# Meta-token values for two value blocks at a time, and transposed keys for two heads at a time, in a two-layer encoder trunk

## The chip, the cores and the metric

The kernel runs on one core of a Trainium2 chip. The metric is the time of one execution on the device in microseconds (us). Lower is better.

## What is computed

528 positions (16 learned meta tokens, then 512 frames) of width 1024 pass through two layers. Layer 0 mixes by convolution and trailing pools, layer 1 by a chunk-causal gated linear attention (GLA); each is followed by a squared-ReLU MLP of width 4096, and a final RMSNorm ends the whole. Only the projections and the recurrence of the GLA matter here:

```
z = h @ w_in
q, k, v, g, r = jnp.split(z, split_at, axis=-1)          # 512, 512, 1024, 1024, 16 columns
k_dec = kc * jnp.exp(total[:, :, :, None, :] - cum)      # keys, decayed to the chunk's end
def step(state, inp):
    q_i, k_i, v_i, tot_i = inp
    state = jnp.exp(tot_i)[..., None] * state + jnp.einsum("bhck,bhcv->bhkv", k_i, v_i)
    o_i = jnp.einsum("bhck,bhkv->bhcv", q_i, state)
```

There are 4 heads (128 key channels, 256 value channels each). The 16 meta tokens are the first chunk; 8 chunks of 64 frames follow. `k_i` and `v_i` enter the state update with the tokens as the contracted index, so the kernel needs values and keys with the tokens on the partitions.

## The kernel before

Activations lie with channels on the partitions (`u_hi`, `u_lo`: 8 tiles of 128 channels by 528 tokens). Every weight block of 1024 x 256 is loaded by SyncE (SP) into one of two buffers of `raw`, split into a rounded half `w_hi` by ScalarE (ACT, `split_hi`, L522) and a rest `w_lo` by VectorE (DVE, `split_lo`, L529), and each product on TensorE (PE) is three passes over these halves. All results go to a ring of four accumulators in PSUM (`ps`, NS = 4). `plan_slots` gives each result its place in one long order, and PE's `start_slot(n)` waits until result n - 4 has been read out. The order of work on every engine is written out by hand; each engine takes its own list strictly in turn, and `filled` (PE has finished a result) and `evacuated` (a reader has emptied it) are the semaphores between them.

Values. `project_v(b, t)` makes the values of block b (256 columns, four blocks) for the frames of tile t (four tiles of 128), with `u` as the stationary operand (`v_tile`, L2122). For t = TT it makes those of the meta tokens (L2153): 8 products in full fp32 with a stationary operand of 32 columns, `um`, which go to four strips of 32 output partitions, and which read the block's weights from `raw` itself. They come as 16 instructions. Before, they are done block by block: after tile 2 in block 0, after the gates of heads 0 and 1 in block 1, first of all in blocks 2 and 3. The load of block b + 2 into `raw` waits until the meta values of block b have been made (`reusable`). ACT reads the values out (L1016 for frames, L1019 for the meta tokens).

Keys. `project_k(hd)` makes one head's keys with channels on the partitions, DVE multiplies them by their decay into one of two halves of `relu` (L1633) and of `km` (L1638), and `flip_k(hd)` turns them on PE by 5 transposes in fp32 (L1892), four for the frames and one for the meta tokens. ACT copies the turned keys to `k_tok` and `k_meta` (`evac_kt`, L1081 and L1083). Before the DVE work of head hd >= 2 there is a wait for the transposes of head hd - 2. PE's order is k0, k1, flip 0, k2, flip 1, k3, flip 2, q0, flip 3, q1, `meta_kv`, q2, and so on. `meta_kv` (L2202) makes the first state from the meta tokens' keys and values; it waits until the turned keys of all four heads have been copied:

```
for hd in range(HEADS):
    evacuated(pe, SLOT["kt", hd])
```

ACT's order in this stretch is: for each head, `split_hi(2 * B_K + hd + 4)`, which makes the half block of weights for q of head hd, followed by the copies of the head before; then the copies of head 3; then four `split_hi(2 * B_Q + hd + 4)`, which make the first four half blocks for the output gate g. A half block of weights goes where the one four half blocks before lay, so each of these first waits until that one has been used up (`half_free`): the half for q of head hd until k of head hd is filled, the half g0 until q0 is filled, g1 until q1, g2 until q2, g3 until q3.

Of the kernel before, what the change touches and what calls it, by code (L numbers as in the profile page):

```python
# [34 lines left out]
HEADS = 4  # L35
# [11 lines left out]
TT = SEQ // P  # L47
# [31 lines left out]
B_K, B_Q, B_G = B_V + 4, B_V + 6, B_V + 8  # L79
# [30 lines left out]
def plan_slots():  # L110

    order = [("gain",)] + [("x", i) for i in range(KD // 2)]
    for c in range(CT):
        order += [("glu", 2 * c)] + [("vec",)] * (c == 0)
        order += [("glu", 2 * c + 1)] + [("quad",)] * (c == 1) + [("h", c)]
    order += [("conv", 2)] + [("p", g) for g in range(PG)]
    order += [("mix", 0), ("mix", 1), ("conv", 3), ("mix", 2), ("mix", 3)]
    order += [("outp", k) for k in range(OUT_MEAN)] + [("mean",)]
    order += [("outp", k) for k in range(OUT_MEAN, OUT_VAR)] + [("var",)]
    order += [("outp", k) for k in range(OUT_VAR, KD)] + [("outc", k) for k in range(KD)]  # L120
    slot = {}

    def add(names):
        for n in names:
            slot[n] = len(slot)

    def ffn(layer, norm):
        for fb in range(FBLK):
            last = layer == 1 and fb == FBLK - 1
            for i in range(2 * KD - (2 if last else 0)):  # L130
                yield ("ffn", layer, fb, i)
                if fb == 0 and i == 0:
                    yield ("stat", norm)
                if last and i == KD + 3:
                    yield ("y", 0)
        if layer == 1:

            yield from (("y", 1), ("end", 0, KD - 2), ("y", 2), ("end", 0, KD - 1), ("y", KD - 2, 0),
                        ("end", 1, KD - 2), ("tstat", 4, 0), ("y", KD - 1, 0), ("end", 1, KD - 1),
                        ("y", KD - 2, 1), ("tstat", 4, 1), ("y", KD - 1, 1))  # L140

    add(order)
    add(ffn(0, 1))
    add([("r",), ("v", 0, 0), ("tstat", 2), ("stat", 2), ("v", 0, 1), ("v", 0, 2), ("v", 0, TT), ("v", 0, 3),
         ("gate", 0), ("gate", 1), ("v", 1, TT), ("v", 1, 0), ("gate", 2), ("gate", 3)])
    add(("v", 1, t) for t in range(1, TT))
    for b in range(2, 4):
        add([("v", b, TT)] + [("v", b, t) for t in range(TT)])
    for h in range(HEADS):
        add([("k", h)] + ([("kt", h - 1)] if h else []))  # L150
    add([("q", 0), ("kt", HEADS - 1), ("q", 1), ("kv", 0), ("q", 2), ("kv", 1), ("kv", 2), ("q", 3),
         ("o", 0), ("g", 0), ("kv", 3), ("kv", 4)])
    for i in range(1, KD - 2):

        late = i // 2 < WIDE_NORMS
        add([("hn", i // 2)] * (i % 2 and not late) + [("g", i)] + [("hn", i // 2)] * (i % 2 and late)
            + [("o", i // 2), ("kv", i + 3), ("kv", i + 4)] * (i % 2 == 0)
            + [("hb", i // 2)] * (i % 2 and not late))
    add([("o", TT - 1), ("g", KD - 2), ("hn", TT - 1), ("hb", TT - 1), ("g", KD - 1)])
    add(("out1", k) for k in range(KD))  # L160
    add(ffn(1, 3))
    return slot


SLOT = plan_slots()


# [34 lines left out]
def raw_count(b):  # L202

    return 16 * (b // 2 + 1 + min(b // 2 + 1, B_POOL // 2) - (b % 2 == 0))


def build_trunk(nc, x, meta_tokens, mix_norm_g, ffn_norm_g, ffn_w1, ffn_w2, cp_w_in, cp_conv_w,
                cp_conv_b, cp_ln_g, cp_ln_b, cp_pool_w, cp_pool_scale, cp_w_out, gla_w_in,
                gla_gate_w2, gla_gate_b, gla_head_g, gla_w_out, final_norm_g, out):
    with ExitStack() as ctx:  # L210
        def sb(name, shape, dt=F32, stack=ctx):
            return stack.enter_context(nc.sbuf_tensor(name, shape, dt))
# [7 lines left out]
        h = sb("h", [P, KD, TOK])  # L220
# [67 lines left out]
        with ExitStack() as gla:  # L288
# [12 lines left out]
            gate = sb("gate", [P, KD, SEQ], F32, gla)  # L301
# [14 lines left out]
        q = decay[:, :, META:]  # L316
# [144 lines left out]
        def w_view(t, n):  # L461

            b, j = divmod(n, 2)
            if B_OUTP <= b < B_F0 or B_V <= b < B_K:
                return half_view(t, n)
            if b == B_F1 + 8 * FBLK - 1 and j == 0:
                return t[:, 0, 0:KD * P].rearrange("p (k n) -> p k n", k=KD)
            return t[:, b % 2, KD * P * j:KD * P * (j + 1)].rearrange("p (k n) -> p k n", k=KD)
# [45 lines left out]
        def split_hi(n):  # L514

            act = nc.scalar
            if n == 0:
                act.wait_ge(first_loaded, 16)
            else:
                act.wait_ge(raw_loaded[n // 2 % 2], raw_count(n // 2))  # L520
            half_free(act, n)
            act.activation(w_view(w_hi, n), half_view(raw, n), ACT.Copy).then_inc(w_hi_ready, 1)  # L522
# [211 lines left out]
        def _(act):  # L734
# [275 lines left out]
            def evac_v(b, t):  # L1010

                cols = slice(256 * b, 256 * (b + 1))
                n = SLOT["v", b, t]
                filled(act, n)
                if t < TT:
                    act.activation(v_tok[:, t, cols], ps[:, n % NS, 0:256], ACT.Copy,  # L1016
                                   scale=rstd_tok[:, t:t + 1]).then_inc(evac[n % NS], 1)
                else:
                    act.activation(v_meta[:, cols], ps[:, n % NS, 0:256], ACT.Copy)\  # L1019
                       .then_inc(evac[n % NS], 1)  # L1020

            def evac_block(b):
                for t in (TT, *range(TT)):
                    evac_v(b, t)

            def gate_abs(hd):
# [5 lines left out]
            def split_v(b):  # L1032
                for j in range(2):
                    split_hi(2 * (B_V + b) + 4 + j)
# [12 lines left out]
               .then_inc(r_parts_ready, 1)  # L1047
            evac_v(0, 2)
            evac_v(0, TT)
            evac_v(0, 3)  # L1050
            gate_abs(0)
            gate_abs(1)
            evac_v(1, TT)
            split_v(0)
            evac_v(1, 0)
            gate_abs(2)
# [5 lines left out]
            for t in range(1, TT):  # L1062
                evac_v(1, t)
            split_v(1)
            evac_block(2)
            split_v(2)

# [8 lines left out]
            def evac_kt(hd):  # L1076

                n = SLOT["kt", hd]
                filled(act, n)
                cols = slice(HK * hd, HK * (hd + 1))  # L1080
                act.activation(k_tok[:, :, cols], ps[:, n % NS, 0:SEQ].rearrange("p (j d) -> p j d", d=HK),  # L1081
                               ACT.Copy)
                act.activation(k_meta[:, cols], ps[:, n % NS, BANK:BANK + HK], ACT.Copy)\  # L1083
                   .then_inc(evac[n % NS], 1)

            for hd in range(HEADS):
                split_hi(2 * B_K + hd + 4)
                if hd:
                    evac_kt(hd - 1)
            evac_kt(HEADS - 1)  # L1090
            for hd in range(HEADS):
                split_hi(2 * B_Q + hd + 4)

            def evac_o(j):
# [90 lines left out]
            t = 3 * KD + KD - 2  # L1185
# [632 lines left out]
        def _(pe):  # L1818
# [320 lines left out]
            def project_v(b, t):  # L2139

                n = SLOT["v", b, t]
                start_slot(n)
                if t < TT:
                    pe.wait_ge(w_lo_ready, GROUPS[B_V + b + 1])
                    for k in range(KD):
                        v_tile(b, t, k)
                    return
                pe.wait_ge(um_ready, 1)
                pe.wait_ge(raw_loaded[(B_V + b) % 2], raw_count(B_V + b))
                r = raw[:, (B_V + b) % 2, :].rearrange("p (k n) -> p k n", k=KD)  # L2150
                for k in range(KD):
                    row = LOW * (k % (P // LOW))
                    last = mm(ps[row:row + LOW, n % NS, 0:256], um[:, k, :], r[:, k, :],  # L2153
                              start=(k < P // LOW), stop=(k >= KD - P // LOW))
                last.then_inc(filled_n, 1)
# [3 lines left out]
                start_slot(SLOT["gate", hd])  # L2159
                plain(SLOT["gate", hd], [(gw2[:, HK * hd:HK * (hd + 1)], r_parts)], FULL)  # L2160

            for t in (1, 2, TT, 3):
                project_v(0, t)
            pe.wait_ge(r_parts_ready, 2)
            pe.wait_ge(small_lo, 3)
            gate(0)
            gate(1)
            project_v(1, TT)
            project_v(1, 0)
            gate(2)  # L2170
            gate(3)
            for t in range(1, TT):
                project_v(1, t)
            for b in range(2, 4):
                for t in (TT, *range(TT)):
                    project_v(b, t)

            def flip_k(hd):
                n = SLOT["kt", hd]
                start_slot(n)  # L2180
                evacuated(pe, SLOT["k", hd])
                kd = relu[:, hd % 2, :]
                for j in range(TT):
                    flip(ps[:, n % NS, P * j:P * (j + 1)], kd[:, META + P * j:META + P * (j + 1)])
                flip(ps[:, n % NS, BANK:BANK + P], km[:, hd % 2, :]).then_inc(filled_n, 1)
# [71 lines left out]

            for hd in range(HEADS):
                project_k(hd)
                if hd:  # L2260
                    flip_k(hd - 1)
            project_q(0)
            flip_k(HEADS - 1)
            project_q(1)
            meta_kv()
            project_q(2)
# [98 lines left out]
```

## Time and profile before

| | |
|---|---|
| time, median of 3 runs | 1091.92 us (1091.76 to 1092.18) |
| the profiled execution's own time | 1093.97 us |
| its span in the trace | 1091.8 us |
| PE busy | 1074.1 us (98%) |
| DVE busy | 803.7 us (74%) |
| ACT busy | 529.5 us (49%) |
| DMA traffic | 102.71 MB, mean 94 GB/s |

The profiled execution took 2.05 us more than the median run. A PE matmul's recorded length includes its way through the array, so neighbours overlap in the record; the distance from one start to the next tells what one costs. In a row of the timeline, "x16" means that 16 instructions in a row are merged.

### The profile page before, as it was taken

To read this page: it belongs to the slowest core of one execution; us is meant where nothing else is said; L and a number is where in the kernel's file an instruction comes from. 1 tells how busy PE (TensorE), PEld (TensorE's weight loads), DVE (VectorE), ACT (ScalarE), POOL (GpSimd) and SP (SyncE) were. 2 spreads that over 40 slices of the span, in tenths; PEclk is the share of its full clock that TensorE was granted. 3 is DMA by queue.
4 is the path that set the end of the run, shared out by engine and by line. 5 is a ranking of instruction groups with operands and counts; after the bars stand their busy time and mean duration, and the time that the engine had idled before them with its cause. 6 is when DMAs were issued, how large, how long until landed. Compare 5 with 4: busy or idle time off the path is not lost.

```text
span 1091.8 us, 18839 instructions
## 1 busy us (share of the span) xinstructions
PE 1074.1 (98%) x7806; PEld 999.3 (92%) x7806; DVE 803.7 (74%) x1155; ACT 529.5 (49%) x794; POOL 31.0 (3%) x85
## 2 busy tenths in 40 slices
PE   7999999999999999999999999999999999999997
PEld 6988999999999999999999887787898898898897
DVE  6899788786786786789563467756786796786785
ACT  6323355454454454466652144544554454454564
POOL 5050000000000000000000000000000000000000
PEclk9999999999999999999999999999999999999999
DMA  7351222134134225222232221232135134133221
GB/s 217 117 146 55 78 78 79 54 106 150 39 117 124 70 78 154 78 79 78 78 117 83 78 71 43 75 116 78 39 116 154 40 116 153 41 116 120 75 78 78
DMA packets 100466, 102.71 MB, mean 94 GB/s; under 512 B 3803, under 2 KB 96717, under 8 KB 100381
## 3 DMA queue, kind: packets, MB, share of 16 engines
q1 hardware_dynamic: 98780, 99.12, 28.8%
q0 software_dynamic: 1536, 2.32, 1.0%
q8 instruction: 62, 1.02, 0.4%
q14 instruction: 24, 0.19, 0.1%
q10 hardware_dynamic: 64, 0.07, 0.0%
HBM read 97.12 MB, written 2.10 MB: 91 GB/s over the span
## 4 chain that ended last, share of the span: by engine, by line
PE 94%; DVE 4%; ACT 1%; issue 1%; DMA 0%; DVEq 0%; ACTq 0%
PE ps L1845 55%; PE ps L2051 28%; PE ps L2122 4%; PE ps L1892 2%; PE ps L2083 1%; PE ps L2232 1%; PE ps L1981 1%; PE ps L1853 1%; DVE win L1357 1%; PE ps L2214 1%; DVE conv L1324 1%; DMA xin<-in_x_dram 0%; PE ps L2153 0%; PE ps L2110 0%; DVE w_lo L529 0%
## 5 line engine op out<-in xcount | busy, mean ns | idle before, releaser
L1845 PE MATMUL ps<-u_lo,w_hi 128*128 128x264 f32 (+1 forms) x1120 | 299.5, 323 | 2.0 <-DVE u_lo L1286 1.4
L1845 PE MATMUL ps<-u_hi,w_hi 128*128 128x264 f32 (+1 forms) x1120 | 295.3, 320 | 0.0
L1845 PE MATMUL ps<-u_hi,w_lo 128*128 128x264 f32 (+1 forms) x1120 | 294.7, 319 | 0.0
L2051 PE MATMUL ps<-c_lo,w_hi 128*128 128x264 f32 (+1 forms) x868 | 246.0, 283 | 0.6 <-DVE w_lo L568 0.6
L2051 PE MATMUL ps<-c_hi,w_hi 128*128 128x264 f32 (+1 forms) x868 | 244.9, 282 | 0.0
L2051 PE MATMUL ps<-c_hi,w_lo 128*128 128x264 f32 (+1 forms) x868 | 244.7, 282 | 0.0
L522 ACT ACTIVATE w_hi<-raw 128x1024 fp32r<-128x1024 f32 x118 | 123.7, 1057 | 164.5 <-PE ps L1845 145.7
L1845 PEld LDWEIGHTS ps<-u_lo,w_hi 128*128 128x128 f32 x1120 | 184.8, 188 | 20.4 <-issue 5.2
L1845 PEld LDWEIGHTS ps<-u_hi,w_hi 128*128 128x128 f32 x1120 | 185.9, 188 | 16.5 <-issue 1.2
L1845 PEld LDWEIGHTS ps<-u_hi,w_lo 128*128 128x128 f32 x1120 | 185.6, 188 | 15.4
L529 DVE TENSOR_TENSOR w_lo<-raw,w_hi 128x1024 fp32r<-128x1024 f32 x118 | 143.7, 1223 | 68.8 <-ACT w_hi L522 66.1
L2051 PEld LDWEIGHTS ps<-c_lo,w_hi 128*128 128x128 f32 x868 | 163.4, 188 | 1.1 <-issue 0.8
L2051 PEld LDWEIGHTS ps<-c_hi,w_hi 128*128 128x128 f32 x868 | 163.5, 188 | 0.2
L2051 PEld LDWEIGHTS ps<-c_hi,w_lo 128*128 128x128 f32 x868 | 163.3, 188 | 0.0
L925 ACT ACTIVATE c_hi<-parts 128x528 fp32r<-128x528 f32 (+3 forms) x132 | 73.3, 576 | 89.7 <-DVE parts L1481 51.6
L1468 DVE TENSOR_TENSOR c_lo<-parts,c_hi 128x528 fp32r<-128x528 f32 (+3 forms) x132 | 81.8, 625 | 30.1 <-ACT c_hi L925 23.8
L568 DVE TENSOR_TENSOR w_lo<-s_sum,w_hi 128x1024 fp32r<-128x1024 f32 x62 | 75.8, 1222 | 11.2 <-ACT w_hi L560 10.8
L1449 DVE SCALAR_TENSOR_TENSOR relu<-ps,rstd 128x528 f32<-128x528 f32 (+1 forms) x64 | 44.7, 699 | 52.0 <-PE ps L1845 51.8
L560 ACT ACTIVATE w_hi<-s_sum 128x1024 fp32r<-128x1024 f32 x62 | 65.7, 1059 | 15.2 <-PE ps L1845 11.5
L560 ACT ACTIVATE w_hi<-raw 128x1024 fp32r<-128x1024 f32 (+1 forms) x62 | 52.4, 845 | 38.9 <-PE ps L2051 30.5
L568 DVE TENSOR_TENSOR w_lo<-raw,w_hi 128x1024 fp32r<-128x1024 f32 (+1 forms) x62 | 59.1, 953 | 9.3 <-ACT w_hi L560 9.3
L1324 DVE SCALAR_TENSOR_TENSOR conv<-conv_in,cw,conv 128x528 f32<-128x528 f32 x60 | 43.2, 763 | 0.5
(264 smaller groups left out, 1321.5 us busy)
## 6 DMA issues: line engine op xcount, KB each, us to landing
raw<-in_ffn_w_dram SPq DMA_DIRECT2D x64, 1024.0 KB, 5.4
raw<-in_gla_w_in_dram SPq DMA_DIRECT2D x12, 1024.0 KB, 5.3
raw<-in_cp_w_in_dram SPq DMA_DIRECT2D x8, 512.0 KB, 5.4
raw<-in_cp_w_out_dram SPq DMA_DIRECT2D x4, 1024.0 KB, 5.2
raw<-in_gla_w_out_dram SPq DMA_DIRECT2D x4, 1024.0 KB, 5.1
shifted<-conv_in POOLq DMA_DIRECT2D x32, 69.5 KB, 2.1
xin<-in_x_dram SPq DMA_DIRECT2D x4, 512.0 KB, 5.7
raw<-in_cp_w_in_dram SPq DMA_DIRECT2D x2, 1024.0 KB, 5.0
```

The costliest lines, as they stand in the source:

```text
L522: act.activation(w_view(w_hi, n), half_view(raw, n), ACT.Copy).then_inc(w_hi_ready, 1)
L529: dve.tensor_tensor(w_view(w_lo, n), half_view(raw, n), w_view(w_hi, n).bitcast(F32), ALU.subtract).then_inc(w_lo_ready, 1)
L560: act.activation(hi, src, ACT.Copy).then_inc(w_hi_ready, 1)
L568: dve.tensor_tensor(lo, src, hi.bitcast(F32), ALU.subtract).then_inc(w_lo_ready, 1)
L925: act.activation(c_hi[:, first:last + 1, j, 0:w], now[:, first:last + 1, :], ACT.Copy)\
L1324: V.scalar_tensor_tensor(out=conv[:, c, :], in0=src, scalar=wt, in1=conv[:, c, :], op0=ALU.mult, op1=ALU.add).then_inc(tap_done[c], 1)
L1449: V.scalar_tensor_tensor(out=relu[:, i % 2, a:b], in0=slot_ap(n, tokens), scalar=0.0, in1=rstd[:, a:b], op0=ALU.max, op1=ALU.mult)\
L1468: V.tensor_tensor(c_lo[:, first:last + 1, j, 0:w], now[:, first:last + 1, :], c_hi[:, first:last + 1, j, 0:w].bitcast(F32), ALU.subtract)\
L1845: last = mm(ps[:, n % NS, c:c + b - a], l, r[:, a - origin:b - origin], start=(k == 0 and i == 0), stop=(k == count - 1 and i == 2))
L1892: return nc.tensor.transpose(dst, src, ident[0:rows, 0:rows])
L2051: last = mm(bank, l[:, 0, j, :], r, start=(fresh and j == 0 and m == 0), stop=(j == KD // 2 - 1 and m == 2), skip_group_check=not fresh)
L2122: last = mm(ps[:, n % NS, 0:256], l, r, start=(k == 0 and i == 0), stop=(k == KD - 1 and i == 2))
```

## The change

PE makes the meta tokens' values for blocks 0 and 1 one right after the other (after tile 2 of block 0), and those of blocks 2 and 3 one right after the other (before all frames of block 2). It transposes the keys of heads 0 and 1 one right after the other, after k2, and those of heads 2 and 3 after q0. The slots, the waits that follow from them, and ACT's lists are reordered to match: ACT copies the turned keys of heads 0 and 1 after the split for q2, and those of heads 2 and 3 after the splits for g0 and g1. SP's and DVE's lists are not touched. No instruction is added or removed.

```
@@ plan_slots
-    add([("r",), ("v", 0, 0), ("tstat", 2), ("stat", 2), ("v", 0, 1), ("v", 0, 2), ("v", 0, TT), ("v", 0, 3),
-         ("gate", 0), ("gate", 1), ("v", 1, TT), ("v", 1, 0), ("gate", 2), ("gate", 3)])
+    add([("r",), ("v", 0, 0), ("tstat", 2), ("stat", 2), ("v", 0, 1), ("v", 0, 2), ("v", 0, TT), ("v", 1, TT),
+         ("v", 0, 3), ("gate", 0), ("gate", 1), ("v", 1, 0), ("gate", 2), ("gate", 3)])
     add(("v", 1, t) for t in range(1, TT))
-    for b in range(2, 4):
-        add([("v", b, TT)] + [("v", b, t) for t in range(TT)])
+    add(("v", b, TT) for b in range(2, 4))
+    add(("v", b, t) for b in range(2, 4) for t in range(TT))
     for h in range(HEADS):
-        add([("k", h)] + ([("kt", h - 1)] if h else []))
-    add([("q", 0), ("kt", HEADS - 1), ("q", 1), ("kv", 0), ...
+        add([("k", h)] + ([("kt", 0), ("kt", 1)] if h == 2 else []))
+    add([("q", 0), ("kt", 2), ("kt", 3), ("q", 1), ("kv", 0), ...
@@ ACT
             evac_v(0, TT)
+            evac_v(1, TT)
             evac_v(0, 3)
             gate_abs(0)
             gate_abs(1)
-            evac_v(1, TT)
             split_v(0)
...
             split_v(1)
+            evac_v(2, TT)
+            evac_v(3, TT)
             evac_block(2)
...
             for hd in range(HEADS):
                 split_hi(2 * B_K + hd + 4)
-                if hd:
-                    evac_kt(hd - 1)
-            evac_kt(HEADS - 1)
-            for hd in range(HEADS):
+                if hd == 2:
+                    evac_kt(0)
+                    evac_kt(1)
+            for hd in range(2):
+                split_hi(2 * B_Q + hd + 4)
+            evac_kt(2)
+            evac_kt(3)
+            for hd in range(2, HEADS):
                 split_hi(2 * B_Q + hd + 4)
@@ PE
-            for t in (1, 2, TT, 3):
-                project_v(0, t)
+            for b, t in ((0, 1), (0, 2), (0, TT), (1, TT), (0, 3)):
+                project_v(b, t)
...
-            project_v(1, TT)
             project_v(1, 0)
...
             for b in range(2, 4):
-                for t in (TT, *range(TT)):
+                project_v(b, TT)
+            for b in range(2, 4):
+                for t in range(TT):
                     project_v(b, t)
...
             for hd in range(HEADS):
                 project_k(hd)
-                if hd:
-                    flip_k(hd - 1)
+                if hd == 2:
+                    flip_k(0)
+                    flip_k(1)
             project_q(0)
-            flip_k(HEADS - 1)
+            flip_k(2)
+            flip_k(3)
             project_q(1)
             meta_kv()
```

## Rows read from the trace of the kernel before

**Rows 1.** The page's part 1: busy time, share of the span, instructions.
```profile
PE 1074.1 (98%) x7806; PEld 999.3 (92%) x7806; DVE 803.7 (74%) x1155; ACT 529.5 (49%) x794; POOL 31.0 (3%) x85
```

**Rows 2.** The page's part 4: the chain that ended last, by engine.
```profile
PE 94%; DVE 4%; ACT 1%; issue 1%; DMA 0%; DVEq 0%; ACTq 0%
```

**Rows 3.** The chain in order of time, key stage: start, length, what.
```profile
571.35 11.68 PE ps L1845 x96
...
583.58 5.85 PE ps L1845 x48
```

**Rows 4.** Timeline, PE, around the meta values of block 0: start, length.
```profile
528.37 0.28 PE L2122 MATMUL ps<-w_hi,u_hi 128*128 128x256 f32 x1
528.49 0.28 PE L2122 MATMUL ps<-w_hi,u_lo 128*128 128x256 f32 x1
528.70 1.07 PE L2153 MATMUL ps<-raw,um 128*32 128x256 f32 x16
...
529.92 0.28 PE L2122 MATMUL ps<-w_hi,u_hi 128*128 128x256 f32 x1
```

**Rows 5.** Timeline, PE, narrower stretches: the last 12 and the last 4 of those 16.
```profile
528.94 0.83 PE L2153 MATMUL ps<-raw,um 128*32 128x256 f32 x12
...
529.37 0.40 PE L2153 MATMUL ps<-raw,um 128*32 128x256 f32 x4
```

**Rows 6.** Timeline, PE, around the transposes of head 0.
```profile
582.63 0.41 PE L1845 MATMUL ps<-u_hi,w_lo 128*128 128x264 f32 x2
...
582.87 0.60 PE L1892 MATMUL ps<-ident,relu 128*128 128x128 f32 x4
...
583.31 0.27 PE L1892 MATMUL ps<-ident,km 128*128 128x128 f32 x1
...
583.67 0.41 PE L1845 MATMUL ps<-u_hi,w_hi 128*128 128x264 f32 x2
```

**Rows 7.** Timeline, ACT, 595 to 609 us: in brackets the idle time before, and what ended it.
```profile
595.92 1.06 ACT L522 ACTIVATE w_hi<-raw 128x1024 fp32r<-128x1024 f32 x1 [4.68 <-PE ps L1845]
596.88 0.58 ACT L1081 ACTIVATE k_tok<-ps 128x512 f32<-128x512 f32 x1
...
602.56 0.60 ACT L1081 ACTIVATE k_tok<-ps 128x512 f32<-128x512 f32 x1 [4.93 <-PE ps L1892]
603.05 0.27 ACT L1083 ACTIVATE k_meta<-ps 128x128 f32<-128x128 f32 x1
603.21 1.06 ACT L522 ACTIVATE w_hi<-raw 128x1024 fp32r<-128x1024 f32 x1
608.22 1.06 ACT L522 ACTIVATE w_hi<-raw 128x1024 fp32r<-128x1024 f32 x1 [3.95 <-PE ps L1845]
```

**Rows 8.** Timeline, PE: the last matmul of q1, and `meta_kv`.
```profile
607.72 0.39 PE L1845 MATMUL ps<-u_hi,w_lo 128*128 128x512 f32 x1
607.96 1.89 PE L2202 MATMUL ps<-v_meta,k_meta 128*128 128x256 f32 x8
```

**Rows 9.** Timeline, all engines: PE waits for a read-out by ACT, near 670 us.
```profile
668.99 1.00 ACT L1097 ACTIVATE o<-ps 128x1024 f32<-128x1024 f32 x1
...
670.13 0.47 PE L1845 MATMUL ps<-u_lo,w_hi 128*128 128x512 f32 x1 [0.53 <-ACT o L1097]
```

**Rows 10.** Stretches: length, busy PE, PEld, DVE, ACT, POOL, granted clock, DMA share, GB/s.
```profile
15.00:18.00 3.00, 1.58 (x13) 1.37 (x12) 2.66 (x5) 3.00 (x6) 2.11 (x4) 1.00 0.76 175
...
108.00:109.00 1.00, 0.00 (x1) 0.04 (x1) 1.00 (x3) 0.41 (x1) 0.00 (x0) 1.00 0.00 0
...
110.00:111.00 1.00, 0.80 (x4) 0.80 (x5) 1.00 (x3) 0.70 (x1) 0.00 (x0) 0.71 0.93 362
111.00:112.00 1.00, 1.00 (x7) 1.00 (x6) 0.50 (x1) 0.23 (x1) 0.00 (x0) 0.50 1.06 414
...
113.00:114.00 1.00, 1.00 (x7) 1.00 (x6) 1.00 (x3) 0.00 (x0) 0.00 (x0) 0.59 0.00 0
```

**Rows 11.** Timeline, ACT, value stage: the read-outs of v(1, 1) to v(1, 3).
```profile
546.52 1.19 ACT L1016 ACTIVATE v_tok<-ps,rstd_tok 128x256 f32<-128x256 f32 x3
```

More of the change, by code:

```diff
@@ L143, in plan_slots @@
     add(ffn(0, 1))
-    add([("r",), ("v", 0, 0), ("tstat", 2), ("stat", 2), ("v", 0, 1), ("v", 0, 2), ("v", 0, TT), ("v", 0, 3),
-         ("gate", 0), ("gate", 1), ("v", 1, TT), ("v", 1, 0), ("gate", 2), ("gate", 3)])
+    add([("r",), ("v", 0, 0), ("tstat", 2), ("stat", 2), ("v", 0, 1), ("v", 0, 2), ("v", 0, TT), ("v", 1, TT),
+         ("v", 0, 3), ("gate", 0), ("gate", 1), ("v", 1, 0), ("gate", 2), ("gate", 3)])
     add(("v", 1, t) for t in range(1, TT))
-    for b in range(2, 4):
-        add([("v", b, TT)] + [("v", b, t) for t in range(TT)])
+    add(("v", b, TT) for b in range(2, 4))
+    add(("v", b, t) for b in range(2, 4) for t in range(TT))
     for h in range(HEADS):
-        add([("k", h)] + ([("kt", h - 1)] if h else []))
-    add([("q", 0), ("kt", HEADS - 1), ("q", 1), ("kv", 0), ("q", 2), ("kv", 1), ("kv", 2), ("q", 3),
+        add([("k", h)] + ([("kt", 0), ("kt", 1)] if h == 2 else []))
+    add([("q", 0), ("kt", 2), ("kt", 3), ("q", 1), ("kv", 0), ("q", 2), ("kv", 1), ("kv", 2), ("q", 3),
          ("o", 0), ("g", 0), ("kv", 3), ("kv", 4)])
@@ L2174, in _ @@
             for b in range(2, 4):
-                for t in (TT, *range(TT)):
+                project_v(b, TT)
+            for b in range(2, 4):
+                for t in range(TT):
                     project_v(b, t)
```

## The prediction

> **What bounds the kernel now.** I read the page's busy shares first: PE is busy for 98% of the span, DVE for 74%, ACT for 49% [rows 1]. The page's chain agrees: 94% of what ends last is PE's own work [rows 2]. So an edit pays only if it shortens PE's list or one of PE's waits, and it costs whatever new wait it puts on PE. The chain in order of time shows that between 515 and 625 us, where all the edits lie, PE runs piece on piece with no other engine between (two of the pieces: [rows 3]). Then I read the timeline of PE at the two kinds of work that move, the meta values and the transposes [rows 4 to 6], to see what entering and leaving them costs. Last I read the timeline of ACT in the key stage [rows 7], because ACT's list is reordered there and PE's `meta_kv` waits for what ACT copies.
>
> **Meta values side by side.** No instruction goes; what can be saved is the price of changing over. In the value stage one matmul starts 0.12 us after the other (528.37 to 528.49). Between 528.49 and 529.92 lie two of these and the 16 instructions of the meta values, so the group costs 1.43 - 0.24 = 1.19 us [rows 4]. Inside it, the last 12 begin at 528.94 and the last 4 at 529.37: two passes over the four strips in 0.43 us, 0.22 us each, and four passes make 0.89 [rows 5]. The remaining 0.30 us is paid once on the way in (the first starts 0.21 us after its forerunner) and once on the way out. When two groups stand side by side, one such 0.30 goes. That happens twice: -0.60 us. Bounds: 0 if the second group, in another accumulator, pays again; 0.60 as nothing else in the group is idle. I take 0.60.
>
> What may eat it: the meta values of block 3 now need the slot of v(1, 1), which ACT reads out at 546.52, the first of three in 1.19 us, so by about 546.9 to 547.0 [rows 11]. By the sum of pieces PE would want that slot at about 547.0, so 0 to 0.15 us; I take 0. SP's loads hang on the meta values too (`reusable`): those of blocks B_V + 3 and B_K + 1 may leave earlier, none later, and the ones wanted first are still issued first. I count nothing for them; the cover is the projections on PE before each block is used, and without it PE would wait at a `w_lo_ready`.
>
> **Transposes of two heads side by side.** From 582.63 to 583.67 lie two pairs of key matmuls and five transposes. A key matmul costs 11.68 / 96 = 0.122 us [rows 3], two pairs 0.49, so the transposes cost 0.55. They start 0.11 us apart (four from 582.87, the fifth at 583.31), and five times 0.11 is 0.55 [rows 6]. Nothing is left for a change-over. The chain says the same: k2, which follows transposes, takes 5.85 us, and k0 and k1 without any between them 11.68, or 5.84 each [rows 3]. So joining them saves 0.0 us; bounds 0 to 0.02. DVE's wait for the transposes of head 0 before the keys of head 2, and of head 1 before head 3, ends 0.55 to 1.1 us later than the keys themselves; k3 (5.84 us) and q0 cover it, so nothing.
>
> **ACT's list in the key stage.** This is the term that decides. Before, ACT copies the turned keys of head 3 at 602.56, as soon as PE has transposed them, and only then makes the splits for g0 and g1. PE works on q1 meanwhile, and the copies end at 603.32, well ahead of `meta_kv` at 607.96 [rows 7, 8]. After, ACT's list is: split g0, split g1, then the copies of heads 2 and 3. Split g1 overwrites the weights of q1, so it waits until q1 is filled: in the trace it starts at 608.22 after 3.95 us of idling for PE [rows 7], 0.26 us after `meta_kv` began. The copies of heads 2 and 3 now stand behind it, and `meta_kv`, the next thing on PE after q1, waits for both. PE takes its list in turn, so everything behind `meta_kv` waits too.
>
> The length of that wait, on the old time scale [rows 7]: split g1 at 608.22; the first copy 0.96 later (as 595.92 to 596.88), 609.18; its meta part 0.49 later (602.56 to 603.05), 609.67; the next head's copy 0.16 later (603.05 to 603.21), 609.83; its meta part at 610.32, which takes 0.27 and ends at 610.59. PE starts 0.14 us after the read-out that it waited for (ACT ends at 669.99, PE starts at 670.13) [rows 9], so at 610.73 in place of 607.96 [rows 8]: +2.77, say +2.8 us. Bounds: 2.4, if the copies come closer together, to 3.0. Nothing downstream gives it back: from `meta_kv` on, the other engines wait for PE, and they are late by as much as PE is.
>
> **The clock.** A wait of 2.8 us can bring PE's clock down. The trace has one fall in the middle of the kernel: PE stood idle through 108 to 109 us, waited for DVE, and then the granted clock was 0.71, 0.50, 0.50 and 0.59 in the four stretches from 110 to 114, that is, about 3.4 us at 1.2 GHz in place of 2.4 [rows 10] (the stretch 112 to 113 is as the one before it). The work lost is 0.29 + 0.50 + 0.50 + 0.41 = 1.7 us. Near 16 us PE was idle for about 1.4 of 3 us and the clock stayed at 1.00 [rows 10]. The new wait is twice as long as either, so I expect the fall. Its price lies between 0 and 1.7 us, since part of the slow time can fall into the wait itself; I take 1.5.
>
> **The sum.** -0.6 (meta values) + 0.0 (transposes) + 2.8 (wait at `meta_kv`) + 1.5 (clock) = +3.7 us, on the profiled span 1091.8 to 1095.5. The profiled execution's own time lies 2.05 us above the median run (1093.97 against 1091.92), so I add the sum to the median: 1095.6 us, 0.34% slower.
>
> **The rivals.**
>
> *The clock stays up.* Then the sum is +2.2 us, 1094.1. For it speaks the wait near 16 us; against it the fall at 110.4 after a wait half as long as the new one [rows 10]. The Trainium skill (TensorE: Matmul & The Clock Gate, section on HAM oscillation and the summary table) lays such falls to idle gaps longer than the one worked out here; by that rule this rival would be the result, while the fall near 110 us in this trace came after a shorter one. 0.18.
>
> *The wait is covered.* If ACT had copied both heads before q1 ends, only the saving would stay: -0.6 us, 1091.3. The place is the split for g1: it would have to start by about 605.3, 2.8 us before PE now wants to go on. Against it: the split ended its wait at 608.22 by PE's q1 [rows 7], and it overwrites what q1 reads. 0.07.
>
> *Joining the meta values saves nothing*, since the second group drains the first all the same or waits for its slot: -0.6 is gone, +4.3 us, 1096.2. Against it: inside a group, pass follows pass at 0.22 us with no sign of a drain between them [rows 5]. 0.10.
>
> *The wait draws another after it* (the clock down for twice as long, or ACT's or DVE's later work, still in order, meets PE once more): about 1097.5. The 98% of PE leave few places where others are tight. 0.05.
>
> **How the numbers follow.** My forecast has 0.60, the rivals 0.18, 0.07, 0.10 and 0.05. About 0.2% (2.2 us) is what a measurement of this kernel can tell from no change. The clock rival lies just on that bound, and I halve it: slower 0.60 + 0.09 + 0.10 + 0.05 = 0.84. Within 0.2%: 0.09 + most of 0.07, together 0.15. Faster by more than 0.2% would need a saving over three times that of the meta values: 0.01. The range goes from the clock rival with the smaller wait (1093.9) to the full wait with the full price of the clock and part of the saving lost (1096.4); it leaves out the covered wait and the second wait, 0.12.
>
> **What would show it.** In the changed kernel's timeline the meta values stand in two runs of 32 instructions, each run about 2.1 us from its forerunner's slot to the next matmul, against twice 1.19 before, and the value stage is 0.6 us shorter; runs of 2.4 us refute the saving. The transposes stand ten in a row, 1.1 us. `meta_kv` (L2202 of before) has an idle time of about 2.8 us ahead of it, ended by ACT's `k_meta` copy, and ACT shows split, k_tok, k_meta, k_tok, k_meta without a gap from q1's end. If there is no such idle time, the main step is wrong. In the few us after it the granted clock is below 1.00 and matmuls start at twice their distance; if it stays at 1.00, the time is about 1094. From there on the stages of both kernels should keep the same lengths; a stage that has changed would be a wait that I have not seen.

## The result, and the profile after

The changed kernel is slower: 1096.24 us in the median of 11 executions against 1092.18 us for the kernel before, a ratio of 1.0031 (95% interval 1.0023 to 1.0039). That is 4.06 us between the medians, where +3.7 was forecast.

The page of the changed kernel, parts 1 and the span, against [rows 1]: no engine has more or less to do, the span has grown.

```profile
span 1094.1 us, 18839 instructions
PE 1074.0 (98%) x7806; PEld 999.2 (91%) x7806; DVE 803.9 (73%) x1155; ACT 530.0 (48%) x794; POOL 31.0 (3%) x85
```

The chain of the changed kernel in order of time (start, length, what), against [rows 3]. Line numbers are 6 or 7 higher from the PE part on: 1851 is the projections, 1898 the transposes, 2128 the values, 2159 the meta values, 2209 `meta_kv`. Those of ACT's copies are 2 higher: 1083 is `k_tok`, 1085 `k_meta`.

```profile
544.39 1.86 PE ps L2159 x32
546.25 22.83 PE ps L2128 x192
569.08 17.52 PE ps L1851 x144
586.60 1.09 PE ps L1898 x10
587.70 11.45 PE ps L1851 x72
599.14 1.09 PE ps L1898 x10
600.23 5.60 PE ps L1851 x24
605.83 0.02 issue
...
605.91 1.06 ACT w_hi L522
606.97 0.49 ACT k_tok L1083
607.46 0.17 ACT k_meta L1085
607.62 0.49 ACT k_tok L1083
608.11 0.18 ACT k_meta L1085
608.29 0.41 issue
608.69 2.46 PE ps L2209 x8
611.16 6.68 PE ps L1851 x24
```

Two things are to be seen. The two runs of 32 meta instructions and the two runs of ten transposes are there, and the chain stays on PE through them. But after q1 (the piece at 600.23) it leaves PE: the split for g1, then the two copies of each of the heads 2 and 3 stand in it one behind the other, and only then comes `meta_kv`. In the kernel before these five were not in the chain at all:

```profile
602.52 5.60 PE ps L1845 x24
608.12 1.73 PE ps L2202 x8
```

PE's timeline around the wait, against [rows 8], shows the length and who ended it, and what came behind:

```profile
605.42 0.40 PE L1851 MATMUL ps<-u_hi,w_lo 128*128 128x512 f32 x1
608.69 2.46 PE L2209 MATMUL ps<-v_meta,k_meta 128*128 128x256 f32 x8 [2.88 <-ACT k_meta L1085]
...
612.23 0.63 PE L1851 MATMUL ps<-u_lo,w_hi 128*128 128x512 f32 x1
612.66 0.63 PE L1851 MATMUL ps<-u_hi,w_hi 128*128 128x512 f32 x1
...
613.96 0.39 PE L1851 MATMUL ps<-u_hi,w_lo 128*128 128x512 f32 x1
614.19 0.40 PE L1851 MATMUL ps<-u_lo,w_hi 128*128 128x512 f32 x1
```

From the last matmul of q1 to `meta_kv` it was 0.24 us before and is 3.27 us now, so PE is 3.03 us late. The matmuls of q2 then start 0.43 us apart up to 613.1 and 0.23 us apart from 613.7 on. The stretches of the changed kernel (length, busy of PE, PEld, DVE, ACT, POOL, granted clock, DMA share, GB/s) say why:

```profile
608.00:610.00 2.00, 1.31 (x6) 1.21 (x7) 0.30 (x1) 0.28 (x2) 0.00 (x0) 1.00 0.22 29
610.00:612.00 2.00, 2.00 (x7) 1.58 (x6) 0.81 (x1) 0.00 (x0) 0.00 (x0) 0.51 1.00 327
612.00:614.00 2.00, 2.00 (x8) 1.56 (x7) 0.42 (x1) 0.00 (x0) 0.00 (x0) 0.64 0.51 173
614.00:616.00 2.00, 2.00 (x10) 1.65 (x9) 0.00 (x0) 0.00 (x0) 0.00 (x0) 1.00 0.01 4
```

The fall begins near 610, after `meta_kv` has started at 608.69. The clock lost 0.49 x 2 + 0.36 x 2 = 1.7 us of full-speed work, the price that [rows 10] show for the fall near 110 us. In this profiled execution that earlier fall did not happen: the same stretch of the changed kernel reads

```profile
111.00:112.00 1.00, 1.00 (x11) 1.00 (x10) 0.52 (x2) 0.70 (x1) 0.00 (x0) 1.00 1.04 408
```

so the two spans (1091.8 and 1094.1) differ by 2.3 us only; the profiled execution of the kernel before has one fall too, at another place.

### The profile page after: what moved, and what is told of

The parts are those of the page before. It is cut to its first block, busy times and chain, and to the rows that moved or that the text cites. A ratio compares the mean times of both kernels' runs of the same rounds, so it can differ in the third digit from the quotient of the medians.

```text
span 1094.1 us, 18839 instructions
## 1 busy us (share of the span) xinstructions
PE 1074.0 (98%) x7806; PEld 999.2 (91%) x7806; DVE 803.9 (73%) x1155; ACT 530.0 (48%) x794; POOL 31.0 (3%) x85
## 4 chain that ended last, share of the span: by engine, by line
PE 93%; DVE 4%; ACT 1%; issue 1%; DMA 0%; DVEq 0%; ACTq 0%
PE ps L1851 55%; PE ps L2057 28%; PE ps L2128 4%; PE ps L1898 2%; PE ps L2089 1%; PE ps L2239 1%; PE ps L1987 1%; PE ps L1859 1%; DVE win L1363 1%; PE ps L2221 1%; DVE conv L1330 1%; DMA xin<-in_x_dram 0%; PE ps L2116 0%; DVE w_lo L529 0%; PE ps L2159 0%
```

## The experiments

Each ran in 11 executions, e4 in 5, next to the kernel before: 1092.30 us in the median of 27 beside e1 to e4, 1092.22 us in the median of 33 beside e5 to e8. Only one execution of each kernel has a trace, but the mean granted clock is on record beside the times of this section and of the changed kernel. Each trace ends at half clock once PE has finished, where it costs nothing; beyond that, the mean is 0.998 or 0.999 in the five traces without another fall and 0.996 or 0.997 in the five with one. Rival theories were that the loss comes of the joined work or the new slots themselves, and, for the clock, that its fall costs nothing.

**e1: the copies first.** The changed kernel with ACT's list mended:

```
-            for hd in range(2):
-                split_hi(2 * B_Q + hd + 4)
+            split_hi(2 * B_Q + 4)
             evac_kt(2)
             evac_kt(3)
-            for hd in range(2, HEADS):
+            for hd in range(1, HEADS):
                 split_hi(2 * B_Q + hd + 4)
```

> The changed kernel, but ACT copies the turned keys of heads 2 and 3 after the split for g0 and before the split for g1. My theory (the loss is PE's wait at meta_kv, made by ACT's order, and the fall of the clock that the wait draws): both are gone, meta_kv starts right after q1, granted clock 1.00 around 600 to 620 us, and the saving at the meta values stays: 0.6 us below the kernel before. Rival (the loss comes of joining the transposes or the meta values themselves, or of the new order of slots): the loss stays, about 4 us above the kernel before.

Measured: the wait is gone and `meta_kv` follows q1 at once (chain of e1, whose line numbers are one lower):

```profile
600.20 5.58 PE ps L1850 x24
605.78 1.73 PE ps L2208 x8
607.50 5.60 PE ps L1850 x24
```

The median is 1093.04 us, ratio 1.0000 (0.9991 to 1.0009), where 0.6 us less than before was expected. The executions lie in two groups, five from 1091.24 to 1091.57 (mean granted clock 0.998 to 0.999) and six from 1093.04 to 1093.79 (0.996 to 0.997). The kernel before has the same two, 22 of 27 from 1091.55 to 1092.56 (0.998 to 0.999) and five from 1093.75 to 1094.09 (0.996). Each group of e1 lies 0.7 us below its counterpart in the mean, so the saving is there; the median hides it, because more of e1's executions are in the upper group. The loss of 4 us is gone, which the rival excluded. Why there are two groups is the subject of e7 and e8.

**e2: the wait filled.** The changed kernel, in `meta_kv` behind `start_slot`; the added products are overwritten:

```
+                for _ in range(12):
+                    mm(ps[:, n % NS, 0:SEQ], u_hi[:, 0, 0:P], u_hi[:, 1, META:], start=True, stop=True)
```

> The changed kernel with 12 matmuls of 512 columns more on PE ahead of meta_kv (their product is overwritten): at 0.233 us each they fill 2.8 us, the length of the wait, so PE is as late as in the changed kernel but never idle. My theory (clock): the granted clock stays at 1.00 between 605 and 620 us and the fall's 1.5 us come back: about 2.2 us above the kernel before. Rival (the wait alone costs all of it, and the clock's fall changes nothing): as the changed kernel, 3.7 to 4.1 us above.

Measured: 1094.42 us, ratio 1.0023 (1.0014 to 1.0032), +2.1 us. PE's timeline and the stretches of e2:

```profile
605.10 2.94 PE L2205 MATMUL ps<-u_hi 128*128 128x512 f32 x12
608.04 1.97 PE L2211 MATMUL ps<-v_meta,k_meta 128*128 128x256 f32 x8
```

```profile
605.00:610.00 5.00, 5.00 (x23) 3.92 (x22) 1.92 (x2) 2.37 (x5) 0.00 (x0) 1.00 0.19 45
610.00:615.00 5.00, 5.00 (x24) 4.02 (x23) 1.22 (x1) 0.00 (x0) 0.00 (x0) 1.00 0.49 168
```

PE is late by nearly the same amount (2.93 us in place of 3.03) but not idle, and the clock stays at 1.00. Against the changed kernel 1.8 us come back: the wait itself costs about 2.1 us net of the saving, and the fall of the clock the rest. By the granted clock nine of the 11 executions are without a fall (1093.94 to 1095.29, at 0.998 to 0.999); two, at 1096.19 and 1096.24, have 0.997. The wait near 108 us, the subject of e7 and e8, is still open in e2, so a fall there would do; these two have no trace.

**e3: the meta values alone.** The kernel before with the meta values side by side; keys, transposes and copies as before (the value half of the change's diff).

> The kernel before with the meta values side by side alone; keys, transposes and ACT's copies as before. My theory: two change-overs of 0.30 us are saved, 0.6 us below the kernel before; in the profile two runs of 32 instructions, each about 2.1 us from the matmul ahead to the matmul behind. Rival (joining saves nothing): 0.

Measured: 1091.75 us, ratio 0.9994 (0.9986 to 1.0003): 0.55 us less between the medians, of the size expected but inside what the times can tell. The trace says it more sharply, in the timeline of the changed kernel around its second run:

```profile
544.11 0.28 PE L2128 MATMUL ps<-w_hi,u_lo 128*128 128x256 f32 x1
544.32 1.93 PE L2159 MATMUL ps<-raw,um 128*32 128x256 f32 x32
546.18 0.39 PE L2128 MATMUL ps<-w_lo,u_hi 128*128 128x256 f32 x1
546.41 0.28 PE L2128 MATMUL ps<-w_hi,u_hi 128*128 128x256 f32 x1
```

From 544.11 to 546.41 it is 2.30 us; two ordinary distances of 0.12 off, 2.06 us for two blocks, against 2 x 1.19 = 2.38 [rows 4]. Each joining saves 0.32 us, both 0.64.

**e4: the keys alone.** The kernel before with the key half of the change (PE's and ACT's lists).

> The kernel before with the transposes joined and ACT's list changed as in the changed kernel; meta values as before. My theory: the whole loss is here, 2.8 us of wait and about 1.5 us of lost clock: 4.3 us above the kernel before, 0.6 us more than the changed kernel. Rival (part of the loss comes of the meta values' new places): less than the changed kernel's 4 us.

Measured: 1096.25 us, ratio 1.0038 (1.0026 to 1.0051), +3.95 us; its waits name `meta_kv` with 2.9 us for ACT's `k_meta`. The loss is in this half, as in the changed kernel within the scatter, and e3, with the other half alone, shows no loss. That it is 0.6 us more than in the changed kernel is not to be told from five executions. Two of the five, at 1095.30 and 1095.54, have a mean clock of 0.998, three, from 1096.25 to 1098.24, have 0.996 to 0.997.

**e5: one copy behind.** The changed kernel with `evac_kt(2)` ahead of the split for g1, `evac_kt(3)` behind it.

> The changed kernel, but of the two copies behind the split for g1 only that of head 3 stays there; head 2 is copied before it. In the changed kernel's profile meta_kv starts 3.04 us later than it would right behind q1, and one head's pair of copies takes 0.64 us of ACT. My theory (the wait is ACT's work that stands between q1's end and the last copy): the wait shrinks by 0.64 to 2.4 us and the fall of the clock stays in most runs, so about 3.3 us above the kernel before. Rival (any copy behind the split costs the same, since the split is what counts): 4 us, as the changed kernel. A third reading (a wait of 2.4 us no longer draws the clock's fall): about 1.8 us.

Measured: 1095.21 us, ratio 1.0020 (1.0012 to 1.0029), +3.0 us. PE's timeline of e5:

```profile
605.10 0.40 PE L1851 MATMUL ps<-u_hi,w_lo 128*128 128x512 f32 x1
607.75 1.99 PE L2209 MATMUL ps<-v_meta,k_meta 128*128 128x256 f32 x4 [2.25 <-ACT k_meta L1085]
```

2.65 us from start to start, 2.41 more than before: the wait shrank by the 0.62 us of one head's copies, so its length is ACT's work behind the split. Four executions lie from 1093.29 to 1094.10 (mean clock 0.998 to 0.999) and seven from 1095.20 to 1095.76 (0.996 to 0.997), 1.9 us apart in the mean: with PE 2.4 us late the clock falls in most executions and not in all. The trace, of an execution at 1095.41, has a fall from 607.8 us on, with a granted clock of 0.50 from 608 to 611.

**e6: q2 ahead of `meta_kv`.** The changed kernel with PE's order q1, q2, `meta_kv` (and the slots to match).

> The changed kernel with ACT's list as it is, but PE makes q2 before meta_kv, so that 5.6 us of matmuls stand between q1 and the wait. My theory: the copies end during q2, PE does not wait, the clock stays at 1.00 there: 0.6 us below the kernel before, as with the copies put first. Rival (ACT's order costs by its late splits and copies whatever PE does meanwhile): the loss stays, or a wait of about 1 us or more shows at the first state updates.

Measured: 1091.52 us, ratio 0.9995 (0.9986 to 1.0003). ACT works in the same order as in the changed kernel, its last copy ends at 609.8, and PE comes to `meta_kv` at 612.90 without a wait (chain of e6):

```profile
601.75 11.15 PE ps L1851 x48
612.90 1.73 PE ps L2209 x8
614.63 1.93 PE ps L2221 x16
616.56 0.08 issue
```

So ACT's order costs nothing by itself; what cost was that PE had nothing between q1 and the copies.

**e7 and e8: the wait near 108 us filled.** e7 is e1, e8 the kernel before, both with 10 matmuls ahead of the third pool map, into its slot, overwritten there:

```
             def mix(g):
...
+                if g == 2:
+                    start_slot(SLOT["mix", g])
+                    for _ in range(5):
+                        for c, a, b in parts(FULL):
+                            mm(ps[:, SLOT["mix", g] % NS, c:c + b - a], u_hi[:, 0, 0:P], u_hi[:, 1, a:b],
+                               start=True, stop=True)
```

> The changed kernel with the copies of heads 2 and 3 ahead of the split for g1, and in layer 0, while PE waits for DVE before the third pool map (near 108 us), 10 matmuls of 264 columns that are overwritten (1.2 us). Theory: the executions of one kernel lie in two groups 1.6 to 1.8 us apart because in some of them this wait draws a fall of the clock and in others not; with PE busy there it never does: all executions within about 0.8 us of each other near 1091.4, 0.7 us below the kernel before's lower group. Rival (the two groups have another cause): two groups remain.

> The kernel before with the same 10 matmuls in the wait near 108 us and nothing else. Theory: one group of executions near 1092.0, none from 1093.5 up. Rival: some 2 in 10 executions from 1093.5 up, as the kernel before has.

Measured: e7 1091.01 us, ratio 0.9991 (0.9982 to 1.0000), e8 1092.27 us, ratio 0.9996 (0.9987 to 1.0005). All executions in us, in order of size:

```
kernel before (33)  1091.48 ... 1092.42 (25), 1093.78 ... 1094.08 (8)
e8 (11)             1091.68 ... 1092.67 (11)
e6 (11)             1090.84 ... 1091.69 (7), 1093.16 ... 1093.27 (4)
e7 (11)             1090.79 ... 1092.19 (11)
```

In both kernels with the filled wait the upper group is missing, and every one of their 22 executions has a mean clock of 0.998 or 0.999. Of the 44 with the wait open (the kernel before and e6) 12 are in the upper group, all at 0.996 to 0.997. e7's executions spread over 1.4 us, where 0.8 was expected. The wait as the trace of the kernel before has it, and the products that fill it in e7 with the stretch behind them:

```profile
109.00 0.48 PE L1845 MATMUL ps<-a_lo,pw_hi 128*128 128x264 f32 x2 [1.35 <-DVE a_lo L1375]
...
110.20 0.65 PE L1845 MATMUL ps<-a_lo,pw_hi 128*128 128x264 f32 x2 [0.24 <-DVE a_lo L1382]
```

```profile
107.36 1.49 PE L1997 MATMUL ps<-u_hi 128*128 128x264 f32 x10
```

```profile
111.00:113.00 2.00, 2.00 (x18) 2.00 (x18) 1.53 (x3) 0.70 (x1) 0.00 (x0) 1.00 0.72 279
```

The profiled execution of e6 is one of its upper group (1093.19), and its stretches show the fall near 110 us, after the same wait:

```profile
107.00:109.00 2.00, 0.65 (x13) 0.18 (x5) 2.00 (x4) 1.35 (x3) 0.00 (x0) 1.00 0.00 0
109.00:111.00 2.00, 1.77 (x11) 1.55 (x12) 2.00 (x4) 0.70 (x1) 0.00 (x0) 0.86 0.71 196
111.00:113.00 2.00, 2.00 (x11) 2.00 (x11) 1.08 (x2) 0.70 (x1) 0.00 (x0) 0.50 0.85 329
```

e1 has six of 11 in the upper group and the kernel before 5 of 27 beside it. e2, e3 and e6, in which this wait is open too, have two, one and four of 11, so e1's six may be chance. Where e1's six executions lost their time was not traced; the granted clock says that it was lost to the clock, and that e7, which differs from e1 by the filled wait alone, has none points to the same place. e7 has the lowest median: 1.2 us below the kernel before, with an interval of the ratio that just reaches 1.0000.

## Why the prediction was right

The time lies in the range and the direction and the mechanism came out as forecast. By its steps:

- *Meta values, -0.60.* Measured 0.64 in the trace (2.06 against 2.38 for two blocks, twice), and 0.55 between medians in e3. No wait for the slot of v(1, 1) arose: the run of 32 at 544.32 is unbroken. The change-over of 0.30 us per group was read correctly as a price paid once on the way in and out. The small rest is in the forecast's own rows: two passes in 0.43 us make 0.86 for four, not 0.89, which leaves 0.33 for the change-over.
- *Transposes, 0.0.* Ten take 1.09 us, two groups of five took 2 x 0.55. Joining them bought nothing; this half of the change carried the cost alone (e4).
- *The wait at `meta_kv`, +2.8.* Measured 3.03 us, start to start, just beyond the bounds of 2.4 to 3.0. ACT's part was right to a few hundredths (1.06 + 0.49 + 0.17 + 0.49 + 0.18 in the chain); what was short is the last step: PE started 0.41 us after ACT's last copy (0.41 in e4 and 0.44 in e5 too), where the row near 670 us had given 0.14 [rows 9]. In `meta_kv` five more waits, for values of block 3 that were read out long before, stand between the wait for the last copy and the first matmul, and near 670 us the wait is the last thing ahead of its matmul; whether those five take the other 0.27 us was not tested. e1 and e6 take the wait away from ACT's side and from PE's, and with it the loss. Behind `meta_kv` no new wait arose: the other waits of PE after 560 us are the same in both traces (0.6, 0.5 and 0.4 us).
- *The clock, +1.5.* In the profiled execution the full 1.7 us, as none of the slow time fell into the wait. The five traces with a fall amid PE's work (the kernel before, the changed kernel, e4, e5 and e6) each lost 1.7 us to it. e2 shows that it is the idleness that draws it: filled, PE was late by about as much and the clock stayed up, 1.8 us less. Two of the 11 executions of the changed kernel, at 1093.91 and 1094.11, are where the rival "the clock stays up" had put them (1094.1), and their mean clock is 0.998; nine are above 1095.8, at 0.996 to 0.997. So the rival is real, it is the rarer outcome: the prediction took the fall for a yes or no of the kernel, and it differs between executions.
- *The starting time.* The prediction took the 2.05 us between the profiled execution and the median for its own time. In fact each execution's time lies about 2.2 us above its span, and the profiled one of the kernel before was one of the upper group, with the fall near 110 us. That is also why the span grew to 1094.1 and not to the 1095.5 of the sum. The sum was put on the median of executions without that fall, so the forecast did not suffer.
- *The range.* Its lower end, the clock rival with the smaller wait, would be 1093.7 by the terms given (-0.6 + 2.4), not 1093.9. The median lies near its upper end: the wait and the clock each came out 0.2 us above the value taken, and the saving only 0.04 us larger. So the errors added up, and the hit does not rest on two that cancelled.

Together, in an execution with the fall at `meta_kv`: -0.64 + 3.03 + 1.7 = +4.1, against 4.06 between the medians.

## What to carry to other kernels

When work is regrouped on the bound engine, go through the lists of the other engines for what was moved behind a wait: here the copies of two heads slid behind a split that waits for the very product that the bound engine makes just before it needs the copies. Joining like work pays where a change-over costs something (here 0.32 us at the strips of 32 columns) and bought nothing where none did (0.0 at the transposes); the distance from start to start on either side of a group tells which. In this kernel a wait on TensorE cost its own length and, in part of the executions, 1.7 us of clock behind it; where it can't be removed, other work for TensorE in it gave the second part back (e2, e7, e8). When one kernel's times lie in groups, the mean granted clock of each execution tells whether a fall of the clock parts them.

## What was not expected of the hardware

Whether the clock falls after one and the same wait differs from one execution to the next. The wait near 108 us (1.35 to 1.36 us, then 0.23 to 0.24 us more) is in the trace of every kernel that leaves it open; going by times and mean clock, 8 of the 33 executions of the kernel before had the fall, and none of the 11 of e8, where it was filled. With PE 2.4 us late (e5) seven of 11 executions have the lower clock and lie 1.9 us above the others, with 3.0 us (the changed kernel) nine of 11 lie 1.9 us or more above the lowest, and two of these, at 1097.39, have lost another 0.9 us or more, in a place that was not traced. The time and the mean clock say that an execution had a fall, and only the one trace of each kernel says where; so the counts rest on there being no third place. The two waits also differ in more than their length: ahead of the one near 108 us PE was on products with 32 stationary columns (L1981), ahead of `meta_kv` on projections with 128, so the shares are not one curve over the length of a wait. The Trainium skill (TensorE: Matmul & The Clock Gate, the table under "Why this matters for your kernels" and the section on HAM oscillation) lays such falls to longer gaps than these; the traces here have them after idle times of 1.35, 2.25 and 2.88 us, and the first two lie well under that mark, so a gap under it is no safety.
